# One transformer layer on 8 cores: the front's transfers in another order, and the output bias added by an accumulating load

**Profiler page.** One profiled execution on the slowest core, in us unless ns is written; L12 is line 12 of the kernel. 1 busy time (PEld: TensorE's weight loads), 2 busy tenths in 40 slices (PEclk: granted clock), 3 DMA queues, 4 the chain that ended last, 5 costly groups with the idle time before them and its releaser, 6 DMA issues.

```text
span 1781.8 us, 27210 instructions; the slowest of 8 cores (1761.6 to 1781.8 us)
## 1 busy us (share of the span) xinstructions
PE 1513.0 (85%) x8078; PEld 709.7 (40%) x8233; DVE 1219.9 (68%) x2281; ACT 851.4 (48%) x1454; POOL 119.0 (7%) x81
## 2 busy tenths in 40 slices
PE   4655408998999899979998899989997999796996
PEld 1333204444544344434543454334443454343532
DVE  2766424666888687967887688778886779764415
ACT  3944104872477336741684257724764268413200
POOL 3002010002000200020001100020002000200000
PEclk9777759999999999999999899999999999998998
DMA  9999982445345453636156414544353515432555
GB/s 153 141 143 122 123 137 30 148 135 139 70 147 178 142 95 111 200 121 130 37 171 188 108 36 138 182 131 89 101 201 119 119 60 166 169 95 65 156 181 195
DMA packets 95111, 230.36 MB, mean 129 GB/s; under 512 B 15892, under 2 KB 35476, under 8 KB 94232
## 3 DMA queue, kind: packets, MB, share of 16 engines
q1 hardware_dynamic: 66440, 186.94, 33.6%
q0 software_dynamic: 28528, 41.67, 18.7%
HBM read 252.47 MB, written 37.10 MB: 163 GB/s over the span
## 4 chain that ended last, share of the span: by engine, by line
PE 52%; DVE 14%; another core or an unknown queue 12%; issue 9%; ACT 6%; DMA 3%; POOL 2%; DVEq 1%; ACTq 0%; POOLq 0%; SPq 0%
PE ps L724 11%; PE ps L739 10%; PE ps L762 9%; PE ps L431 7%; PE ps L805 4%; PE ps L477 3%; DMA hidT<-xpreT 2%; DVE xh L1256 2%; PE ps L481 2%; DVE lt L1256 2%; DVE lt L1307 2%; PE ps L787 2%; DVE pg_sb L1661 1%; DVE hidT L1256 1%
## 5 line engine op out<-in xcount | busy, mean ns | idle before, releaser
L739 PE MATMUL ps<-h1T,wgu 128*128 128x512 bf16 x1352 | 333.5, 379 | 13.1 <-DVE hidT L1627 10.5
L724 PE MATMUL ps<-h1T,wgu 128*128 128x512 bf16 x1394 | 336.9, 380 | 4.2 <-ACT h1T L1116 1.6
L762 PE MATMUL ps<-wdn,hidT 128*128 128x512 bf16 x1197 | 292.9, 395 | 9.2 <-DVE hidT L1627 4.3
L431 PE MATMUL ps<-hidT,w_in_sb 128*128 128x512 bf16 x720 | 164.1, 385 | 61.7 <-DMA hidT<-xpreT 60.0
L739 PEld LDWEIGHTS ps<-h1T,wgu 128*128 128x128 bf16 x1408 | 136.8, 98 | 177.0 <-issue 16.3
L1627 DVE TENSOR_TENSOR hidT<-hs_sb,ps 128x512 bf16<-128x512 f32 x176 | 120.5, 684 | 124.9 <-PE ps L739 72.1
L724 PEld LDWEIGHTS ps<-h1T,wgu 128*128 128x128 bf16 x1408 | 137.3, 98 | 166.8 <-issue 8.4
L762 PEld LDWEIGHTS ps<-wdn,hidT 128*128 128x128 bf16 x1232 | 118.8, 102 | 155.1 <-issue 43.8
L1256 DVE SCALAR_TENSOR_TENSOR xh<-xh,st,vrow_sb 128x1024 f32<-128x1024 f32 (+1 forms) x132 | 168.2, 1283 | 8.1 <-DVE st L1613 0.9
L1837 POOL TENSOR_TENSOR xh<-xh,vrow_sb 128x1024 f32<-128x1024 f32 (+1 forms) x33 | 83.9, 2548 | 1153.2 <-DMA xh<-xmain 1153.0
L1123 ACT ACTIVATE hs_sb<-ps 128x512 f32<-128x512 f32 x176 | 105.0, 596 | 105.3 <-PE ps L726 61.7
(11 more groups left out here) (275 smaller groups left out, 2122.7 us busy)
## 6 DMA issues: line engine op xcount, KB each, us to landing
wgu<-wgu_b SPq DMA_DIRECT2D x176, 512.0 KB, 4.3
wdn<-wdn_b SPq DMA_DIRECT2D x198, 256.0 KB, 2.9
xh<-xmain SPq DMA_DIRECT2D x32, 512.0 KB, 4.9
yp<-xh SPq DMA_DIRECT2D x32, 512.0 KB, 5.8
wgu_b<-w_gu POOLq DMA_DIRECT2D x6, 1536.0 KB, 113.3
hidT<-xmainT POOLq DMA_DIRECT2D x8, 1024.0 KB, 22.4
hidT<-xpreT POOLq DMA_DIRECT2D x7, 1024.0 KB, 18.3
wdn_b<-w_dn POOLq DMA_DIRECT2D x2, 1536.0 KB, 97.6
```

What stands on the lines that cost most here:

```text
L431: m = pe.matmul(out, w_in_sb[:, k, col:col + 128], xT[:, k, 0:ncol], start=k == 0, stop=k == 7)
L724: m = pe.matmul(bG[:, :], wgu[:, sl, 0, k, :], h1T[:, k, :], start=k == 0, stop=k == 7)
L739: m = pe.matmul(bU[:, :], wgu[:, sl, 1, k, :], h1T[:, k, :], start=k == 0, stop=k == 7)
L762: m = pe.matmul(ps[s][:, :], hidT[:, f, s * 128:(s + 1) * 128], wdn[:, i % 4, f2, :], start=f == 0, stop=f == NF - 1)
```

**Starting point.**

| what | value |
|---|---|
| time, median of 3 (lowest to highest) | 1785.02 us (1782.57 to 1785.45) |
| the profiled execution | time 1783.29 us, span 1781.8 us |
| PE / DVE / ACT / POOL busy | 1513.0 / 1219.9 / 851.4 / 119.0 us |
| GpSimd's queue (q0) | 28,528 packets, 41.67 MB, 18.7% of 16 engines |
| SyncE's queue (q1) | 66,440 packets, 186.94 MB, 33.6% |
| first FFN matmul of M0 (L724) | 313.09 us |
| PE idle ahead of the first projection of tile 9 (L431) | 59.1 us, to 272.08 us |
| DMA share, 40 slices of 44.5 us | 9999982445345453636156414544353515432555 |

**Reference program.**

```python
z = jnp.einsum('bsd,de->bse', x, w_in) + b_in
...
mixed = jnp.concatenate([rms_norm(y_lru, g_lru), rms_norm(y_attn, g_attn)], axis=-1)
y_mix = jnp.einsum('bse,ed->bsd', mixed, w_out) + b_out
h1 = layer_norm(ALPHA * x + y_mix, ln1_g, ln1_b)
hid = jax.nn.silu(jnp.einsum('bsd,df->bsf', h1, w_gate)) * jnp.einsum('bsd,df->bsf', h1, w_up)
ffn = jnp.einsum('bsf,fd->bsd', hid, w_down)
h2 = layer_norm(ALPHA * h1 + ffn, ln2_g, ln2_b)
```

**Patch.** Three things change. The x of M0, the norm vectors (`vrow` from the output bias on) and the casts go through GpSimd's queue alone, in a new order: vectors, x of subtiles 0 and 1, output weights, casts 0 to 3, x of subtiles 2 and 3, casts 4 to 6; then GpSimd adds the bias for SMP and M0, loads the two transposed inputs of tile 9, and issues cast 7 and the four down casts. For tiles from 9 on, SyncE fills `xh` with the scaled bias from `vrow` (SBUF to SBUF), and GpSimd issues a DMA that adds x to it.

```diff
@@ DVE, h_evac
-                ve.wait_ge(*o_g[n, s, "XB"])
+                ve.wait_ge(*(d_xb[s][n] if n > M0 else o_g[n, s, "XB"]))
@@ GpSimd
+        def first_x(s):
+            po.dma_start(out=xh[:, 0, s, :], in_=xmain[128 * s:128 * s + 128, :]).then_inc(*d_xf[s].tick(M0))
+
         def residual(n):
             _, nsub, nt = n_of(n)
             for s in range(nsub):
-                po.wait_ge(*(d_xs if n == SMP else d_x[s])[n])
+                po.wait_ge(*(d_xs if n == SMP else d_xf[s] if n == M0 else d_x[s])[n])
                 h = h_of(n, s, 1)
-                po.tensor_tensor(h, h, vrow[0:nt, OFF_BOUT:OFF_BOUT + 1024], ALU.add).then_inc(*o_g.tick(n, s, "XB"))
+                if n > M0:
+                    r0 = 512 * (n - M0) + 128 * s
+                    po.dma_start(out=h, in_=xmain[r0:r0 + 128, :], accum_op=ALU.add).then_inc(*d_xb[s].tick(n))
+                else:
+                    po.tensor_tensor(h, h, vrow[0:nt, OFF_BOUT:OFF_BOUT + 1024], ALU.add).then_inc(*o_g.tick(n, s, "XB"))
...
         po.dma_start(out=masks, in_=masks_d).then_inc(*c_mask.tick("s"))
+        po.dma_start(out=vrow[:, OFF_BOUT:NV], in_=vrow_d[0, OFF_BOUT:NV].partition_broadcast(128)).then_inc(*c_norm.tick())
+        for s in range(2):
+            first_x(s)
         for i in range(2):
             po.dma_start(out=w_out_sb[:, 4 * i:4 * i + 4, :],
                          in_=w_out[i * 512:(i + 1) * 512, :].rearrange("(k p) n -> p k n", p=128)).then_inc(*c_wout.tick(i))
-        for i in range(6):
+        for i in range(4):
+            gu_cast(i)
+        po.wait_ge(*q_p[T0, 3, "KV"])
+        for s in range(2, 4):
+            first_x(s)
+        for i in range(4, 7):
             gu_cast(i)
         po.wait_ge(*c_norm.all())
...
         residual(SMP)
-        for i in range(6, 8):
-            gu_cast(i)
-        for i in range(4):
-            dn_cast(i)
         residual(M0)
         xT_load(PX + M0 + 1)
         xT_load(M0 + 1)
+        gu_cast(7)
+        for i in range(4):
+            dn_cast(i)
@@ SyncE, x_load (tiles from 9 on; the waits ahead of it are as before)
-            sp.dma_start(out=xh[:, n % 2, s, :], in_=xmain[r0:r0 + 128, :]).then_inc(*d_x[s].tick(n))
+            sp.dma_start(out=xh[:, n % 2, s, :], in_=vrow[:, OFF_BOUT:OFF_BOUT + 1024]).then_inc(*d_x[s].tick(n))
@@ SyncE, front
-        sp.wait_ge(*q_p[T0, 3, "KV"])
-        sp.dma_start(out=vrow[:, OFF_BOUT:NV], in_=vrow_d[0, OFF_BOUT:NV].partition_broadcast(128)).then_inc(*c_norm.tick())
-        for s in range(4):
-            x_load(M0, s)
```

More of the change, by code:

```diff
@@ L318, in emit @@
     d_x = [lane("d_x%d" % s, 16) for s in range(4)]
+    d_xf = [lane("d_xf%d" % s, 16) for s in range(4)]
+    d_xb = [lane("d_xb%d" % s, 16) for s in range(4)]
     d_xs = lane("d_xs", 16)
@@ L1909, in x_load @@
         def x_load(n, s):
-            if n == M0:
-                pass
-            elif n > M0 + 1:
+            if n > M0 + 1:
                 sp.wait_ge(*d_y[s][n - 2])
@@ L1917, in x_load @@
                 sp.wait_ge(*s_p[NB // 2, "PV"])
-            r0 = 512 * (n - M0) + 128 * s
-            sp.dma_start(out=xh[:, n % 2, s, :], in_=xmain[r0:r0 + 128, :]).then_inc(*d_x[s].tick(n))
+            sp.dma_start(out=xh[:, n % 2, s, :], in_=vrow[:, OFF_BOUT:OFF_BOUT + 1024]).then_inc(*d_x[s].tick(n))
         def rope_load(n):
```

**Forecast.** The DMA engines were taken as the limit in the front, full up to about 260 us. From 1785 us, 40 us for the front and 14 us for the later tiles gave 1731 us, 8 in 10 between 1700 and 1763 us.

**After the run.** The edit saved 3.7% of the run time.

The changed kernel took 1720.09 us (median of 4 runs, lowest 1713.01 us) against 1784.83 us (median of 4). The ratio to the kernel before is 0.9626, with a 95% interval of 0.9596 to 0.9657: 3.7% faster. One of the four runs, 1843.52 us, had a lower granted clock on one die and is not in the ratio (without it the median is 1719.87 us); the figures of the experiments leave such runs out as well. The profiled execution took 1719.87 us; its slowest core is core 6, with a span of 1718.3 us. The kernel before was profiled on core 0.

The account below looks back on a forecast made before the run.

Parts of the forecast that it names:

- the late input as the cause: Front: TensorE idles 59.1 us for tile 9's transposed input, issued late behind GpSimd's 98.0 us wait; expected by 200 to 215 us.
- 40 us of the 60 arrive: Front: the earlier input alone would give some 60 us, but the FFN of M0 starves for weights, leaving 40 us.
- the limit named: Front: the FFN of M0 starts with three blocks in hand, then starves until the casts end at about 275 to 285 us.
- The slow block: FFN of M0: a 512 KB weight block takes about 24.5 us while casts are queued, not 3.5 us.
- 14 us from the missing adds: Later tiles: without GpSimd's adds stretching VectorE's work, 2 us is taken back in each of seven tiles.
- I charge nothing: Later tiles: accumulating loads, 2 MB a tile, start some 30 us earlier, so no cost against the next tile's transposed inputs.
- The strongest way to slower: Later tiles: accumulating loads over 25 us each delay transposed inputs, 90 us in all, ending about 1835 us; slower 0.05.

**Why the prediction was right in its direction and its sum, and where it was off.**

The forecast was 1731 us; the change measured 1720.09 us.

**What caused the outcome.** Two gains that overlap little. With the new order of the front alone the kernel was 1.4% faster (ratio 0.9862), with the bias fill and the accumulating loads alone 1.7% (0.9828), with both 3.7% (0.9626). In the front the transposed input of tile 9 is issued at 158.96 us, not at 257.78, and the point behind step 18 of M0's down phase at which GpSimd issues the next prefix input (called the mark here) comes 37.3 us earlier in the median of the cores. In the later tiles GpSimd's adds no longer hold up VectorE: TensorE's waits for the masked scores fell from 34.5 to 6.2 us in the median, and the five periods of a tile from that mark to the same point of tile 13 are 26.8 us shorter. Some 9 us of these are not idle time but matmuls that run at a higher granted clock: after the waits for the masked scores the kernel before ran for some us at the lower level (0.50, 1.2 GHz).

**The front: the late input as the cause.** Forecast: x crawls beside the casts, GpSimd waits for it, and the input behind it would come at 200 to 215 us instead. It was issued at 158.96 us and took 40.6 us to land, so at about 199.5 us, ahead of the time at which TensorE was ready (214.11 us). Right, and slightly better than the forecast. Whether it came early because x left SyncE's queue or because the input was put ahead of the last casts was not tried apart.

**The front: 40 us of the 60 arrive, since weights for the FFN of M0 come slowly while casts run.** The size was right at the mark, 37.3 us; with the order of the front alone it was 33.1 us there, and the ratio gave 25 us of time. The fourth block of the FFN of M0, forecast to move from about 323 us to the casts' end at 275 to 285 us, moved from 318.7 to 282.5 us. The wait seen on most cores was another one, that for the rotary table of tile 9, issued by SyncE (up to 21.2 us), which the forecast did not have. Yet the limit named was the true one: with the table fetched early the FFN started 15.0 us earlier and reached the same mark (400.0 against 399.1 us), with 13.0 us of waits for gate and up weights. The slow block was right too: there the load of the fourth block took 18.6 to 24.5 us, where the forecast had 24.5, and its weights came when the casts ended.

On how a load of SyncE's queue fares beside GpSimd's casts, the Trainium skill, "DMA: Bandwidth & Descriptors", section "Queues, rings and completion order", says that each DMA engine takes turns between the queues it has work for, one packet of descriptors at a time. The trace agrees in so far as both queues move together, the slow side being SyncE's, some 24.5 us for 512 KB against 4.9 us in the median of all tiles. No run here changes the size of a packet, so that this is the reason is not shown.

**The later tiles: 14 us from the missing adds.** This is the term that was mis-sized. The mechanism was right: the scan beside an add fell from 3.04 to 1.28 us, and the waits for the masked scores went with it. But 2 us a tile was a guess at part of the 41.0 us that TensorE waited for these scores. The adds cost 9.0 us a tile: with the new front and the adds kept, the five periods take 950.2 us, and with neither adds nor accumulating loads 905.0 us. About 2.4 us of the 9.0 is TensorE's granted clock, which the forecast left out: the same matmuls are busy for 890.9 us in these periods with the adds and for 878.8 us without them (medians of the cores with complete records).

The Trainium skill, "SBUF — State Buffer", section "SBUF: two separate sides", says that VectorE and GpSimd share one pair of ports, and that a VectorE instruction with two inputs in SBUF and a GpSimd instruction that reads SBUF take it one at a time: the one that starts first holds it until its end, and the other blocks. The trace agrees: the scan, which reads two tiles of SBUF, took 1.76 us longer beside the add, and the mask multiply, which does so too, 550 ns in the mean before and 421 ns after.

**The later tiles: "I charge nothing" for the accumulating loads.** This step failed. The forecast looked for a collision with the next tile's transposed inputs, and there was none: a load lands in 9 us, and the last one of the down phase shown is issued 20 us ahead of them. The collision was with the down weights of the tile in work. With x loaded plainly and no bias added, the five periods take 905.0 us, not 920.7, which is 3.1 us a tile, TensorE's waits for the down weights go from 17.1 us to none, the DMA engines are 64% and not 86% busy from 360 to 400 us (core 0), and the kernel takes 1688.51 us. So the adds' 9.0 us a tile, less 3.1 us for the traffic, left 5.9 us (5.4 us when measured against the kernel before), where 2 were forecast. The two errors went opposite ways, and the front gave somewhat less than its 40 us. That the sum came within 11 us of the measured time is in part luck.

**The strongest way to slower** needed 25 us for one accumulating load. It took 9.0 us in the median and 11.7 at most, and did not come about.

**What to carry to other kernels.**

Where one engine's program waits for a transfer that shares the DMA engines with bulk work, all that stands behind it is late as well; put small, needed transfers ahead of the bulk in the same queue, but count the gain only to the next consumer of the same bandwidth, here the FFN's own weights. Moving an elementwise add from GpSimd into a DMA can pay though GpSimd is nearly idle: what counts is what the add held up on VectorE, and TensorE's clock after the waits that follow from it. It is paid in DMA traffic, so look at what is streamed in that very stretch: here it ate a third of the worth.

**What the runs showed of the hardware that was not expected.**

- A load of 512 KB that adds to SBUF landed in 9.0 us in the median of 28, against 4.9 us for a plain load of the same rows in the kernel before (on another queue, beside less traffic), and never took more than 11.7 us.
- GpSimd's add of 128x1024 float32, 2.33 us at its shortest, was worth 9.0 us a tile for four of them, about as much as the time they ran (4 x 2.33 = 9.3 us), though GpSimd was only 7% busy.
- Waits of 3 to 8 us for the masked scores, in most tiles of the kernel before, were followed by matmuls at a granted clock of 0.50; with x loaded plainly and no adds no such wait was left, and the clock was 1.00 on every core over the five periods.
- A wait that ended last by the profile, 21.2 us for the rotary table, was worth nothing that could be measured when it was taken away: the start of the FFN moved by 15.0 us, the mark by under 1 us, and the time came back as waits for weights.
